# Skewed rows in place of margins: where a PE-bound transformer kernel lays its matmul operands in SBUF

## The chip, the cores and the metric

The kernel runs on one core of a Trainium2 chip. The metric is the time of one execution in microseconds of device time. The engines named here are PE (TensorE: matmuls, and its weight loads as PEld), ACT (ScalarE), DVE (VectorE), POOL (GpSimd) and SP (SyncE), whose queue issues the DMAs.

## The reference

A trunk of two post-norm layers on 256 positions of width 2048, in f32. Each layer is: an input projection; a token mixer (multi-scale causal pooling in layer 0, causal differential attention with partial rotary in layer 1) beside a 4-head cross-attention into 256 memory tokens; one output projection of both; a layernorm; a gated FFN (2 x 5632 wide) with a causal depthwise conv of width 3; a layernorm. Cut to what matters:

```python
for i in range(DEPTH):                      # DEPTH = 2
    h = x @ w_in                            # 2048 -> 2048 (layer 0), 2048 -> 5120 (layer 1)
    mix = pool_mixer(h, ...) if i % 2 == 0 else rmsnorm(diff_attention(h, ...))
    mem_o = mem_attention(q_mem, mem, mem_w_kv[i])         # kv = mem @ w_kv
    y = concatenate([mix, mem_o], axis=-1) @ w_out[i]
    x = layernorm(ALPHA * x + y, ln1_g[i], ln1_b[i])
    hc = causal_conv3(x @ w_up)                            # 2048 -> 11264
    f = (silu(hc[..., :D_FF]) * hc[..., D_FF:]) @ w_down   # 5632 -> 2048
    x = layernorm(ALPHA * x + f, ln2_g[i], ln2_b[i])
```

## The kernel before, in words

Every large product is made from three fp32r matmuls: each operand is split into a rounded part (hi) and the rest (lo), and `product3` (L1384 to L1386) adds hi x hi, hi x lo and lo x hi in PSUM.

The unit of work is a granule: 128 rows of a weight matrix by 512 columns. SP loads four granules at a time into `raw` (four slots). For each granule ACT writes `w_hi` from `raw` (L457), DVE writes `w_lo` = `raw` - `w_hi` (L807), and PE uses both. `w_hi` and `w_lo` have eight rows of 512 elements, taken in turn, so row = granule number modulo 8. The activations lie transposed in `xT` (16 k-tiles, each 256 hi and then 256 lo elements) and, for the down projection, in `act` (44 such tiles); `memT` and `dT` have the same form in earlier stages.

There are two kinds of granule. In a features granule (`features_granule`: memory keys, pool input, the FFN's up projection) the weights are stationary, 128 columns at a time, and the activations move: 12 matmuls of 256 columns. In a tokens granule (`tokens_granule`: output projections, attention input, down projection) the activations are stationary and the weights move: 6 matmuls of 512 columns, and in the last chunk some of 256 columns. So in a features granule the moving stream reads `xT` while the next weight load reads `w_hi` or `w_lo`, and in a tokens granule it is the other way round. The loops run over chunks of 512 output columns, within a chunk over pieces of four granules. The FFN's loops are hardware loops; the rest is written out.

The first granules of some stages are split ahead into buffers of their own inside the region of the activations (`up_head_w_hi`, `diff_head_w_hi`, `last_w_hi` and their lo), with unskewed rows of 512.

Tensors are laid out in SBUF in the order in which the program names them, each starting at a multiple of 32 bytes of its partition. The tensors of a region overlay each other by stage: `xT` comes first in each, then `act`, or what the stage needs. Two unused tensors, `split_margin` (64 bytes, ahead of `raw`) and `moving_margin` (192 bytes, ahead of the regions), only push what follows them. With every row a multiple of 512 bytes, the distance from a row of `w_hi` or `w_lo` to a tile of `xT`, `act`, `memT` or `dT`, taken modulo 512 bytes, is then the same everywhere:

```python
    sb("split_margin", [P, SPLIT_MARGIN])
    raw = sb("raw", [P, SLOTS, PIECE * CHUNK])
    w_hi = sb("w_hi", [P, HALVES * PIECE, CHUNK], F32R)
    w_lo = sb("w_lo", [P, HALVES * PIECE, CHUNK], F32R)
    x_tok = sb("x_tok", [P, TT, D])
    conv = sb("conv", [P, 2, 2, 512])
    gb = sb("gb", [P, 2, CHUNK])
    sb("moving_margin", [P, MOVING_MARGIN])
```

Of the kernel before, what the change touches and what calls it, by code (L numbers as in the profile page):

```python
# [15 lines left out]
F32 = mybir.dt.float32  # L16
F32R = mybir.dt.float32r
I32 = mybir.dt.int32
ALU = mybir.AluOpType
ACT = mybir.ActivationFunctionType  # L20
AX = mybir.AxisListType

P = 128
DEPTH = 2
S = 256
TT = S // P
D = 2048
KT = D // P
MEM_HEADS = 4
MEM_W = 512  # L30
MIX = D - MEM_W
MIX_T = MIX // P
# [4 lines left out]
HEADS = 12  # L37
# [4 lines left out]
FF_T = D_FF // P  # L42
CHUNK = 512
PIECE = 4
SLOTS = 4
HALVES = 2
SPLIT_MARGIN, MOVING_MARGIN = 16, 48
FF_CHUNKS = D_FF // CHUNK
DIFF_W = 3 * MIX + MEM_W

# [10 lines left out]
PAD = max(WINDOWS)  # L61
# [105 lines left out]
def build(nc, a):  # L167
    ctx = ExitStack()

    def sb(name, shape, dt=F32, stack=ctx):  # L170
        return stack.enter_context(nc.sbuf_tensor(name, shape, dt))

    def sem(name):
        return ctx.enter_context(nc.semaphore(name))


    sb("split_margin", [P, SPLIT_MARGIN])
    raw = sb("raw", [P, SLOTS, PIECE * CHUNK])
    w_hi = sb("w_hi", [P, HALVES * PIECE, CHUNK], F32R)
    w_lo = sb("w_lo", [P, HALVES * PIECE, CHUNK], F32R)  # L180
    x_tok = sb("x_tok", [P, TT, D])
    conv = sb("conv", [P, 2, 2, 512])
    gb = sb("gb", [P, 2, CHUNK])
    sb("moving_margin", [P, MOVING_MARGIN])

    def region(name, parts):

        stack = ExitStack()
        made = [sb(f"{name}_{n}", shape, dt, stack) for n, shape, dt in parts]
        stack.close()  # L190
        return made

    split_x = ("xT", [P, KT, 2, S], F32R)

    xT, act = region("ffn", [split_x, ("act", [P, FF_T, 2, S], F32R)])
    _, kvbuf, qmT0, memT, mem_raw, x_raw = region("memory", [
        split_x, ("kv", [P, 8, 512], F32), ("qmT", [P, MEM_HEADS, S], F32), ("memT", [P, KT, 2, S], F32R),
        ("mem", [P, KT, S], F32), ("x", [P, KT, S], F32)])

    _, _, _, dT, pool_h, pool_a, pool_b, probs0 = region("pool", [  # L200
        split_x, ("kv", [P, 8, 512], F32), ("qmT", [P, MEM_HEADS, S], F32), ("dT", [P, MIX_T, 2, S], F32R),
        ("h", [P, 4, PAD + S], F32), ("a", [P, 4, PAD + S], F32), ("b", [P, 4, PAD + S], F32),
        ("probs", [P, 2, TT, S], F32)])
    _, h_tok, qkT, qmT1, kv1, probs1, scores, square, rot = region("diff", [
        split_x, ("h_tok", [P, TT, DIFF_W], F32), ("qkT", [P, HEADS, 2 * S], F32), ("qmT", [P, MEM_HEADS, S], F32),
        ("kv", [P, 4, 512], F32), ("probs", [P, 2, TT, S], F32),
        ("scores", [P, TT, 2, S], F32), ("square", [P, 2 * TT, P], F32), ("rot", [P, 4, 128], F32)])
    held_split = [(f"w_{x}", [P, PIECE, CHUNK], F32R) for x in ("hi", "lo")]
    _, _, up_hi, up_lo = region("up_head", [split_x, ("act", [P, FF_T - 2 * PIECE, 2, S], F32R)] + held_split)
    _, diff_hi, diff_lo = region("diff_head", [split_x] + held_split)  # L210
    out_gb, last_hi, last_lo = region("last", [("gb", [P, 2, D], F32)] + held_split)
    sb("regions", [P, (KT + FF_T) * 2 * S])

    table = sb("table", [P, DEPTH, TABLE])
    ident = sb("ident", [P, P])
    mask = sb("mask", [P, P])
# [18 lines left out]
    pos_i = sb("pos_i", [P, TT], I32)  # L235
    trig = sb("trig", [P, 7, TT, ROPE_HALF])

    acc = ctx.enter_context(nc.psum_tensor("acc", [P, 8, 512], F32))
    kv1_dram = nc.dram_tensor("kv1_dram", [P, 4, 512], F32, kind="Internal").ap()
    qmT = (qmT0, qmT1)  # L240
    probs = (probs0, probs1)
    kv = (kvbuf, kv1)
# [23 lines left out]
    s_kv = Stream(None, 4, 4)  # L266
# [14 lines left out]
    hi_made = sem("hi_made")  # L281
# [163 lines left out]
    def _(act_e):  # L445
        def hi_granule(st, c, k, j):
            if j == 0:
                act_e.wait_ge(piece_loaded[k % SLOTS], st.loaded(c, k))
            hi, _ = split_place(st, c, k, j)
            free = st.split_free(c, k, j)  # L450
            if st in split_head and isinstance(c, int) and (c, k) == (0, 0):
                free = s_down0.granule(3, 2, 0) if st is s_diff else s_out[0 if st is s_up0 else 1].used(0)
            if st is s_down1 and isinstance(c, int) and (c, k) == (3, st.pieces - 1):
                free = s_up1.used(2 * FF_CHUNKS - 1)
            if not (isinstance(free, int) and free <= 0):
                act_e.wait_ge(granule_used, free)
            nc.scalar.activation(hi, raw[:, k % SLOTS, j * CHUNK:j * CHUNK + st.width],  # L457
                                 ACT.Copy).then_inc(hi_made, 1)
# [106 lines left out]
        def kv_out(c):  # L565
            act_e.wait_ge(granule_used, s_kv.used(c))
            b = 2 * (c % 2)
            nc.scalar.activation(kvbuf[:, 2 * c:2 * c + 2, :], acc[:, b:b + 2, :], ACT.Copy).then_inc(kv_evacuated, 1)


        def mem_hi(lo, hi):
            for part, loaded in zip(MEM_PARTS, mem_loaded):
                if part[0] == lo:
                    act_e.wait_ge(loaded, 16)
            nc.scalar.activation(memT[:, lo:hi, 0, :], mem_raw[:, lo:hi, :], ACT.Copy).then_inc(hi_split["mem"], 1)

        def x_hi(b):
            if b % 2 == 0:
                act_e.wait_ge(x_loaded[b // 2], 16)
            nc.scalar.activation(xT[:, 2 * b:2 * b + 2, 0, :], x_raw[:, 2 * b:2 * b + 2, :], ACT.Copy).then_inc(hi_split["x"], 1)  # L580

        for n in range(16):
            c, k = n // 4, n % 4
            for j in range(PIECE):
                i = PIECE * n + j
                if i < 2:
                    mem_hi(i, i + 1)
                elif i < KT and i % 2 == 0:
                    mem_hi(i, i + 2)
                if i < SINGLES:  # L590

                    act_e.wait_ge(granule_loaded[i], 16)
                    nc.scalar.activation(w_hi[:, s_kv.split_at(k, j), :], raw[:, k, j * CHUNK:(j + 1) * CHUNK], ACT.Copy).then_inc(hi_made, 1)
                else:
                    hi_granule(s_kv, c, k, j)
                if 8 <= n and j == 1:
                    x_hi(n - 8)
                if c > 0 and k == 0 and j == 3:
                    kv_out(c - 1)
                if (n, j) == (13, 0):  # L600
                    act_e.wait_ge(ident_made, 2)
                    nc.scalar.activation(ident_r[:, :], ident[:, :], ACT.Copy).then_inc(rounded, 1)
                    nc.scalar.activation(mask_r[:, :], mask[:, :], ACT.Copy).then_inc(rounded, 1)
                if (n, j) == (15, 1):
                    act_e.wait_ge(trig_arg, 1)
                    nc.scalar.activation(trig[:, 0:2, :, :].rearrange("p a t n -> p (a t n)"),
                                         trig[:, 2:4, :, :].rearrange("p a t n -> p (a t n)"), ACT.Sin).then_inc(trig_made, 1)
# [16 lines left out]
        for n in range(16):  # L624
            c, k = n // 4, n % 4
# [28 lines left out]
        for l in range(DEPTH):  # L654
# [118 lines left out]
            last = FF_CHUNKS - 1  # L773
# [1012 lines left out]
```

## Time and profile before

| | |
|---|---|
| median of 3 runs | 2147.19 us (2145.54 to 2148.54) |
| the profiled execution: time, span | 2145.54 us, 2143.7 us |
| instructions | 39882, of them 14652 matmuls |
| PE, PEld | 2115.2 us (99%), 1947.3 us (91%) |
| DVE, ACT | 1377.7 us (64%), 1118.6 us (52%) |
| POOL | 2.2 us |
| DMA | 408.81 MB, 54.6% of 16 engines' time |
| granted TensorE clock, mean | 0.994 |

The time is that of a whole execution; the span runs from its first to its last instruction. Busy times are unions of the engine's instructions. A matmul's busy time includes the drain of its pipeline, which overlaps the next one, so the pace of PE is read from the starts of successive matmuls or from how many fall in a stretch, and not from the mean duration of one.

### The profile page before, as it was taken

How to read it: one execution, taken by the hardware profiler on the slowest of the kernel's cores; microseconds unless marked ns; L12 is line 12 of the kernel's file. 1: busy time of each engine (PE TensorE's matmuls, PEld its weight loads, DVE VectorE, ACT ScalarE, POOL GpSimd, SP SyncE). 2: the span in 40 equal slices, each digit the busy share in tenths (PEclk: the TensorE clock that was granted, in tenths of full speed). 3: DMA queues.
4: the chain of work that ended last, by engine and by line, in shares of the span. 5: the costliest groups of instructions: out<-in, count | busy, mean ns of one | idle time of the engine just before them, and what ended most of it. 6: DMA issues, size and time to landing. Idle time of an engine off the chain costs nothing.

```text
span 2143.7 us, 39882 instructions
## 1 busy us (share of the span) xinstructions
PE 2115.2 (99%) x14652; PEld 1947.3 (91%) x14652; DVE 1377.7 (64%) x2505; ACT 1118.6 (52%) x2105; POOL 2.2 (0%) x11
## 2 busy tenths in 40 slices
PE   9999999999999999999999999999999999999997
PEld 8999889999999998889787888899999999988886
DVE  5667666767666675455666558676767666665556
ACT  5654555545555554445555556465556455554442
POOL 0000000000000000000000000000000000000000
PEclk9999999999999999999999999999999999999999
DMA  9654646565555555555454454645565555466552
GB/s 340 236 168 157 220 154 214 201 213 176 204 179 204 177 210 178 183 208 181 166 180 167 156 177 152 218 152 187 186 221 180 210 178 202 157 252 213 185 190 98
DMA packets 203970, 408.81 MB, mean 191 GB/s; under 512 B 7792, under 2 KB 9584, under 8 KB 203120
## 3 DMA queue, kind: packets, MB, share of 16 engines
q1 hardware_dynamic: 203888, 407.71, 54.6%
q8 instruction: 52, 0.85, 0.2%
q14 instruction: 30, 0.25, 0.0%
HBM read 404.53 MB, written 3.15 MB: 190 GB/s over the span
## 4 chain that ended last, share of the span: by engine, by line
PE 93%; DVE 5%; ACT 1%; issue 1%; DMA 0%; ACTq 0%; DVEq 0%; SPq 0%
PE acc L1386 30%; PE acc L1384 30%; PE acc L1385 30%; DVE w_lo L807 1%; PE acc L1498 0%; PE acc L1665 0%; ACT w_hi L457 0%; DVE x_tok L954 0%; PE acc L1639 0%; PE acc L1545 0%; PE acc L1563 0%; DVE x_tok L957 0%; PE acc L1669 0%; PE acc L1708 0%; DVE conv L995 0%
## 5 line engine op out<-in xcount | busy, mean ns | idle before, releaser
L807 DVE TENSOR_TENSOR w_lo<-raw,w_hi 128x512 fp32r<-128x512 f32 (+1 forms) x1468 | 950.4, 687 | 413.3 <-ACT w_hi L457 408.1
L457 ACT ACTIVATE w_hi<-raw 128x512 fp32r<-128x512 f32 x1460 | 849.8, 627 | 435.2 <-PE acc L1386 426.4
L1384 PE MATMUL acc<-ffn_xT,w_hi 128*128 128x256 f32 x3040 | 844.5, 278 | 1.7 <-DVE w_lo L807 1.7
L1386 PE MATMUL acc<-ffn_xT,w_lo 128*128 128x256 f32 x3040 | 841.1, 277 | 0.0
L1385 PE MATMUL acc<-ffn_xT,w_hi 128*128 128x256 f32 x3040 | 841.1, 277 | 0.0
L1384 PEld LDWEIGHTS acc<-ffn_xT,w_hi 128*128 128x128 f32 x3040 | 572.4, 188 | 3.2 <-DVE w_lo L807 2.8
L1385 PEld LDWEIGHTS acc<-ffn_xT,w_hi 128*128 128x128 f32 x3040 | 570.7, 188 | 0.2
L1386 PEld LDWEIGHTS acc<-ffn_xT,w_lo 128*128 128x128 f32 x3040 | 570.7, 188 | 0.0
L995 DVE SCALAR_TENSOR_TENSOR conv<-acc,table,conv 128x255 f32<-128x255 f32 (+1 forms) x352 | 153.6, 478 | 238.8 <-ACT conv L552 226.9
L1386 PE MATMUL acc<-w_hi,ffn_act 128*128 128x512 f32 (+1 forms) x780 | 287.6, 369 | 0.0
L1385 PE MATMUL acc<-w_lo,ffn_act 128*128 128x512 f32 (+1 forms) x780 | 286.3, 367 | 0.0
L1384 PE MATMUL acc<-w_hi,ffn_act 128*128 128x512 f32 (+1 forms) x780 | 283.9, 364 | 0.0
L1384 PE MATMUL acc<-w_hi,ffn_xT 128*128 128x512 f32 (+1 forms) x600 | 233.3, 389 | 0.9 <-DVE ffn_xT L828 0.9
L1386 PE MATMUL acc<-w_hi,ffn_xT 128*128 128x512 f32 (+1 forms) x600 | 228.7, 381 | 0.0
L1385 PE MATMUL acc<-w_lo,ffn_xT 128*128 128x512 f32 (+1 forms) x600 | 227.0, 378 | 0.0
L552 ACT ACTIVATE conv<-acc,table 128x256 f32<-128x256 f32 x176 | 85.1, 564 | 219.1 <-PE acc L1386 219.1
L1385 PEld LDWEIGHTS acc<-w_lo,ffn_act 128*128 128x128 f32 x780 | 146.4, 188 | 26.9
L1384 PEld LDWEIGHTS acc<-w_hi,ffn_act 128*128 128x128 f32 x780 | 146.4, 188 | 25.7
L1386 PEld LDWEIGHTS acc<-w_hi,ffn_act 128*128 128x128 f32 x780 | 146.6, 188 | 22.8
L1386 PEld LDWEIGHTS acc<-w_hi,ffn_xT 128*128 128x128 f32 x600 | 112.7, 188 | 21.8
L1384 PEld LDWEIGHTS acc<-w_hi,ffn_xT 128*128 128x128 f32 x600 | 112.8, 188 | 21.0 <-DVE ffn_xT L828 1.8
L1385 PEld LDWEIGHTS acc<-w_lo,ffn_xT 128*128 128x128 f32 x600 | 112.9, 188 | 20.5
(222 smaller groups left out, 1155.2 us busy)
## 6 DMA issues: line engine op xcount, KB each, us to landing
raw<-in_ffn_w_up SPq DMA_DIRECT2D x176, 1024.0 KB, 4.9
raw<-in_ffn_w_down SPq DMA_DIRECT2D x88, 1024.0 KB, 5.1
raw<-in_diff_w_in SPq DMA_DIRECT2D x40, 1024.0 KB, 5.1
raw<-in_w_out SPq DMA_DIRECT2D x32, 1024.0 KB, 5.1
raw<-in_pool_w_in SPq DMA_DIRECT2D x16, 1024.0 KB, 5.3
raw<-in_mem_w_kv SPq DMA_DIRECT2D x14, 1024.0 KB, 11.5
gb<-in_ln_g SPq DMA_DIRECT2D x12, 256.0 KB, 5.2
gb<-in_ln_b SPq DMA_DIRECT2D x12, 256.0 KB, 6.8
```

Source lines behind the costliest of these rows:

```text
L457: nc.scalar.activation(hi, raw[:, k % SLOTS, j * CHUNK:j * CHUNK + st.width], ACT.Copy).then_inc(hi_made, 1)
L552: ins = nc.scalar.activation(conv[:, s, b, f * S:(f + 1) * S], acc[:, 2 * s + b, f * S:(f + 1) * S], ACT.Identity, bias=table[:, l, bass.d ...
L807: nc.vector.tensor_tensor(lo, raw[:, k % SLOTS, j * CHUNK:j * CHUNK + st.width], hi.bitcast(F32), ALU.subtract).then_inc(lo_made, 1)
L995: ins = nc.vector.scalar_tensor_tensor(to, acc[:, 2 * s + b, f * S:(f + 1) * S - lag], table[:, l, bass.ds(col, 1)], to, ALU.mult, ALU.add)
L1384: pe.matmul(out, w[0], x[0], start=start, stop=False, skip_group_check=True)
L1385: pe.matmul(out, w[0], x[1], start=False, stop=False, skip_group_check=True)
L1386: return pe.matmul(out, w[1], x[0], start=False, stop=stop, skip_group_check=True)
```

## The change

Both margins are gone. A row of `w_hi` and `w_lo` is 16 elements (64 bytes) longer, and a k-tile of `xT` 8 elements (32 bytes) longer; the added elements are never read or written. `xT` becomes a view of the first 512 elements of each of its rows. The rows of `act`, `memT`, `dT` and of the head buffers stay as they were. The regions are moved behind the small tensors (`table` to `trig`), and the placeholder `regions` is dropped. No instruction is added, removed or moved.

```diff
-SPLIT_MARGIN, MOVING_MARGIN = 16, 48
+W_SKEW, X_SKEW = 16, 8
...
-    sb("split_margin", [P, SPLIT_MARGIN])
     raw = sb("raw", [P, SLOTS, PIECE * CHUNK])
-    w_hi = sb("w_hi", [P, HALVES * PIECE, CHUNK], F32R)
-    w_lo = sb("w_lo", [P, HALVES * PIECE, CHUNK], F32R)
+    w_hi = sb("w_hi", [P, HALVES * PIECE, CHUNK + W_SKEW], F32R)
+    w_lo = sb("w_lo", [P, HALVES * PIECE, CHUNK + W_SKEW], F32R)
     x_tok = sb("x_tok", [P, TT, D])
     conv = sb("conv", [P, 2, 2, 512])
     gb = sb("gb", [P, 2, CHUNK])
-    sb("moving_margin", [P, MOVING_MARGIN])
...
-    split_x = ("xT", [P, KT, 2, S], F32R)
-    xT, act = region("ffn", [split_x, ("act", [P, FF_T, 2, S], F32R)])
...
-    sb("regions", [P, (KT + FF_T) * 2 * S])
-
     table = sb("table", [P, DEPTH, TABLE])
...
     trig = sb("trig", [P, 7, TT, ROPE_HALF])
 
+    split_x = ("xT", [P, KT, 2 * S + X_SKEW], F32R)
+
+    x_rows, act = region("ffn", [split_x, ("act", [P, FF_T, 2, S], F32R)])
+    xT = x_rows[:, :, 0:2 * S].rearrange("p k (h s) -> p k h s", h=2)
...
-                    nc.scalar.activation(w_hi[:, s_kv.split_at(k, j), :], raw[:, k, j * CHUNK:(j + 1) * CHUNK], ACT.Copy).then_inc(hi_made, 1)
+                    nc.scalar.activation(w_hi[:, s_kv.split_at(k, j), 0:CHUNK], raw[:, k, j * CHUNK:(j + 1) * CHUNK], ACT.Copy).then_inc(hi_made, 1)
```

## Rows read from the trace of the kernel before

**Rows 1.** The page: engines, granted clock, and the chain that ended last.

```profile
PE 2115.2 (99%) x14652; PEld 1947.3 (91%) x14652; DVE 1377.7 (64%) x2505; ACT 1118.6 (52%) x2105; POOL 2.2 (0%) x11
PEclk9999999999999999999999999999999999999999
PE 93%; DVE 5%; ACT 1%; issue 1%; DMA 0%; ACTq 0%; DVEq 0%; SPq 0%
```

**Rows 2.** Waits of ACT and DVE: total us, times, longest us.

```profile
ACT w_hi L457 <- PE acc L1386: 426.4, 553, 6.3
DVE w_lo L807 <- ACT w_hi L457: 408.1, 461, 6.2
```

**Rows 3.** Groups by form: count, busy us, mean ns, idle before by releaser.

```profile
L1384 PE MATMUL acc<-ffn_xT,w_hi 128*128 128x256 f32 x3040 | 844.5, 278 | 1.7 <-DVE w_lo L807 1.7
...
L1384 PE MATMUL acc<-w_hi,ffn_act 128*128 128x512 f32 x612 | 237.5, 388 | 0.0
L1384 PE MATMUL acc<-w_hi,ffn_xT 128*128 128x512 f32 x536 | 215.6, 402 | 0.9 <-DVE ffn_xT L828 0.9
...
L1384 PE MATMUL acc<-w_hi,ffn_act 128*128 128x256 f32 x168 | 46.4, 276 | 0.0
...
L1384 PE MATMUL acc<-memory_memT,w_hi 128*128 128x256 f32 x128 | 36.4, 285 | 1.2 <-DVE w_lo L807 1.2
...
L1386 PE MATMUL acc<-w_hi,memory_memT 128*128 128x512 f32 x64 | 25.2, 394 | 0.0
```

**Rows 4.** Line L1384 by operands: duration min/median/max ns, first and last start.

```profile
L1384 PE MATMUL acc<-ffn_xT,w_hi x3040: 276/276/469, 95.6 to 1888.9; 128*128 128x256 f32 x190
...
L1384 PE MATMUL acc<-w_hi,ffn_act x780: 276/388/390, 786.4 to 2127.8; 128*128 128x512 f32 x153, 128*128 128x256 f32 x42
...
L1384 PE MATMUL acc<-pool_dT,w_hi x36: 276/281/386, 193.2 to 206.2; 128*128 128x256 f32 x36
...
L1384 PE MATMUL acc<-ffn_xT,up_head_w_hi x24: 283/283/415, 301.7 to 1410.2; 128*128 128x256 f32 x24
```

**Rows 5.** Timeline of PE in the up projection's loop: start us, duration us.

```profile
559.93 0.28 PE L1384 MATMUL acc<-ffn_xT,w_hi 128*128 128x256 f32 x1
...
561.29 0.28 PE L1384 MATMUL acc<-ffn_xT,w_hi 128*128 128x256 f32 x1
```

**Rows 6.** Stretches, PE alone: two up projections, two slower ones; columns: length, busy (matmuls), clock.

```profile
335.00:370.00 35.00, 35.00 (x302) 1.00 0.56 192
...
375.00:770.00 395.00, 394.22 (x3473) 1.00 0.55 192
1465.00:1495.00 30.00, 30.00 (x257) 1.00 0.75 246
1500.00:1885.00 385.00, 384.49 (x3387) 1.00 0.55 194
```

**Rows 7.** Timeline of PE near the end: 256-column matmuls on w_hi and w_lo.

```profile
2123.83 0.28 PE L1386 MATMUL acc<-w_hi,ffn_act 128*128 128x256 f32 x1
...
2128.07 0.28 PE L1386 MATMUL acc<-w_hi,ffn_act 128*128 128x256 f32 x1
```

**Rows 8.** Timeline of PE: features matmuls whose weights are in the head buffer.

```profile
305.30 0.28 PE L1384 MATMUL acc<-ffn_xT,up_head_w_hi 128*128 128x256 f32 x1
...
306.26 0.28 PE L1386 MATMUL acc<-ffn_xT,up_head_w_lo 128*128 128x256 f32 x1
```

**Rows 9.** Timeline of PE in the down projection: 512-column matmuls from w_hi and w_lo.

```profile
899.67 0.39 PE L1384 MATMUL acc<-w_hi,ffn_act 128*128 128x512 f32 x1
...
901.05 0.39 PE L1384 MATMUL acc<-w_hi,ffn_act 128*128 128x512 f32 x1
```

**Rows 10.** Stretches: busy us (instructions) of PE, PEld, DVE, ACT, POOL; clock, DMA.

```profile
600.00:700.00 100.00, 100.00 (x884) 100.00 (x884) 63.82 (x114) 51.68 (x95) 0.00 (x0) 1.00 0.58 202
...
800.00:900.00 100.00, 100.00 (x439) 82.05 (x438) 52.14 (x79) 44.22 (x71) 0.00 (x0) 1.00 0.52 184
...
1900.00:2000.00 100.00, 100.00 (x438) 82.04 (x438) 54.36 (x83) 46.52 (x75) 0.00 (x0) 1.00 0.59 210
```

**Rows 11.** Timeline of PE in the last chunk: 512-column matmuls from the last buffers.

```profile
2120.95 0.39 PE L1386 MATMUL acc<-last_w_hi,ffn_act 128*128 128x512 f32 x1
...
2122.31 0.39 PE L1386 MATMUL acc<-last_w_hi,ffn_act 128*128 128x512 f32 x1
```

More of the change, by code:

```diff
@@ L183, in build @@
     gb = sb("gb", [P, 2, CHUNK])
-    sb("moving_margin", [P, MOVING_MARGIN])
[L186 to L191, printed above, removed]
-    split_x = ("xT", [P, KT, 2, S], F32R)
-    xT, act = region("ffn", [split_x, ("act", [P, FF_T, 2, S], F32R)])
[L196 to L211, printed above, removed]
-    sb("regions", [P, (KT + FF_T) * 2 * S])
     table = sb("table", [P, DEPTH, TABLE])
@@ L236, in build, with region @@
     trig = sb("trig", [P, 7, TT, ROPE_HALF])
+    def region(name, parts):
+        stack = ExitStack()
+        made = [sb(f"{name}_{n}", shape, dt, stack) for n, shape, dt in parts]
+        stack.close()
+        return made
+    split_x = ("xT", [P, KT, 2 * S + X_SKEW], F32R)
+    x_rows, act = region("ffn", [split_x, ("act", [P, FF_T, 2, S], F32R)])
+    xT = x_rows[:, :, 0:2 * S].rearrange("p k (h s) -> p k h s", h=2)
+    _, kvbuf, qmT0, memT, mem_raw, x_raw = region("memory", [
+        split_x, ("kv", [P, 8, 512], F32), ("qmT", [P, MEM_HEADS, S], F32), ("memT", [P, KT, 2, S], F32R),
+        ("mem", [P, KT, S], F32), ("x", [P, KT, S], F32)])
+    _, _, _, dT, pool_h, pool_a, pool_b, probs0 = region("pool", [
+        split_x, ("kv", [P, 8, 512], F32), ("qmT", [P, MEM_HEADS, S], F32), ("dT", [P, MIX_T, 2, S], F32R),
+        ("h", [P, 4, PAD + S], F32), ("a", [P, 4, PAD + S], F32), ("b", [P, 4, PAD + S], F32),
+        ("probs", [P, 2, TT, S], F32)])
+    _, h_tok, qkT, qmT1, kv1, probs1, scores, square, rot = region("diff", [
+        split_x, ("h_tok", [P, TT, DIFF_W], F32), ("qkT", [P, HEADS, 2 * S], F32), ("qmT", [P, MEM_HEADS, S], F32),
+        ("kv", [P, 4, 512], F32), ("probs", [P, 2, TT, S], F32),
+        ("scores", [P, TT, 2, S], F32), ("square", [P, 2 * TT, P], F32), ("rot", [P, 4, 128], F32)])
+    held_split = [(f"w_{x}", [P, PIECE, CHUNK], F32R) for x in ("hi", "lo")]
+    _, _, up_hi, up_lo = region("up_head", [split_x, ("act", [P, FF_T - 2 * PIECE, 2, S], F32R)] + held_split)
+    _, diff_hi, diff_lo = region("diff_head", [split_x] + held_split)
+    out_gb, last_hi, last_lo = region("last", [("gb", [P, 2, D], F32)] + held_split)
     acc = ctx.enter_context(nc.psum_tensor("acc", [P, 8, 512], F32))
```

## The prediction

> **What bounds the kernel now.** I read the page first, then the groups by form, the waits, the busy times by stretch, and last the timeline of single matmuls, where the answer lies. The page says that PE is busy 99% of the span, at full granted clock but for short spots, and that 93% of the chain that ended last is PE [rows 1]. The waits say the same from the other side: ACT stands 426.4 us waiting for PE to give back a row of `w_hi`, and DVE 408.1 us for ACT behind it [rows 2]. So nothing counts here but how fast PE issues matmuls, and that has to be read from their starts, since their durations overlap.
>
> The groups give the numbers of matmuls on `w_hi` and `w_lo`. Each row stands for one of the three lines of `product3`. Of 256 columns there are 3040 on `xT`, 168 on `act`, 128 on `memT` [rows 3], 36 on `dT` [rows 4], and 64 more on `xT` in the last chunks of the output projections (600 less the 536 of 512 columns, counting by form): 3436, times three 10,308. Of 512 columns: 612 + 536 + 64 = 1212, times three 3636 [rows 3].
>
> Their pace depends on the place of the operands:
>
> - 256 columns, operands in the common buffers, loop of the up projection: 12 matmuls in 561.29 - 559.93 = 1.36 us, 113.3 ns each [rows 5]. The 395 us of one whole up projection have 3473 matmuls, some 113.8 ns each with its small stops [rows 6].
> - The same kind in other stretches, unbroken: 36 in 2128.07 - 2123.83 = 4.24 us, 117.8 ns [rows 7]. The stretch 1465:1495 has 257 in 30 us, about 117.8 ns once the two or three that only reach into it are taken off [rows 6]. PE holds one of two steady paces at the same addresses. It holds, with short breaks, in about 150:215, 313:368, 1455:1500 and 2121:2128 (335:370 has 302 in 35 us, partly the faster one [rows 6]): some 170 us, 1400 matmuls. That count is an estimate.
> - 256 columns, weights in the head buffer: 8 in 306.26 - 305.30 = 0.96 us, 120.0 ns [rows 8], and the modelled duration is 283 ns on all but a few, where the common buffers have 276 [rows 4].
> - 512 columns, common buffers: 6 in 901.05 - 899.67 = 1.38 us [rows 9]; by the counts of 439 and 438 in 100 us, less 1.7, 229 ns each [rows 10]. From `last_w_hi`: 6 in 1.36 us, 226.7 ns [rows 11].
>
> ACT and DVE come and go beside these matmuls (44 to 64 of each 100 us, [rows 10]), and the steady pace doesn't move with them. It moves with which pair of buffers the moving stream and the weight load under it read.
>
> **The distances.** I name by D the distance from the start of the weight load's row to the start of the moving row, modulo 512 bytes; sizes are from the declarations. Before: from `w_hi` to `xT` are 3 x 16384 + 8192 + 4096 + 192 = 61,632 bytes, so D = 192 in a features granule, and 320 (its negative) in a tokens granule. The head and last buffers are whole multiples of 2048 behind `xT`, so D = 0. Hence D = 192 gives 113.3 or 117.8 ns, D = 0 gives 120.0; at 512 columns D = 320 gives 229, D = 0 gives 226.7.
>
> After: from `w_hi` to `xT` are 2 x 16896 + 16384 + 8192 + 4096, and 8544 of small tensors (each rounded up to 32) = 71,008 bytes, so 352. In tile kt it is D = 352 + 32 kt - 64 (kt mod 8), or that plus 256 where a stage starts on the other half of the rows. Over the 16 tiles it takes each multiple of 32 below 512 once. Taken modulo 128, four tiles have 64 (as 192 and 320 before), four have 0 (as the head buffers), eight have 32 or 96, which no matmul of the trace has. `act` and `memT` have unskewed rows, so there D = 160 + 64 r for tokens (or its negative for features), always one of the unknown kind. That 128 bytes is the period I read by is a choice: it is the smallest that keeps 0 apart from 192 and 320.
>
> **The sum.** No instruction comes or goes, so all of it is pace times count.
>
> Features and other 256-column matmuls: today's mean is 113.3 + 1400 x 4.5 / 10,308 = 113.9 ns. The quarter at 64 stays at 113.9. The quarter at 0 goes to 120.0 [rows 8]. The half without a row is bounded by the two ends of what the trace shows, 113.3 and 120.0; being between the two known places, I take the middle, 116.7. Mean 116.8, so +2.9 x 10,308 = +30 us; with the unknown half at 113.3, +12 us, at 120.0, +47 us.
>
> Tokens, 3636 matmuls: between 226.7 [rows 11] and 229 at the known places; the middle for all, -1.2 x 3636 = -4 us; at 226.7 for all -8 us. The upper bound is the slowest of the three lines now: durations run from 388 ns (L1384) to 394 (L1386) [rows 3], so the slowest lies some 3 ns above the mean of 229; 232 for all gives +11 us.
>
> What costs nothing: the writes of ACT and DVE into rows that now start 64 bytes apart, and of the DMAs into `raw`, which moves by 64 bytes. The cover is the 426 and 408 us in which they wait [rows 2]; in the stretch 600:700 DVE would have to go from 64 to near 100 of 100 us before PE waited [rows 10]. If that cover were gone, each 1% of DVE's 1378 us would cost 14 us. I leave out a gain or loss from the few matmuls on head buffers (under 1 us).
>
> Sum: 2145.5 (the profiled execution, 1.8 above its span) + 30 - 4 = 2171.5; that execution was 1.65 below the median. I say 2171. The likeliest case's own range goes from +12 - 8 = +4 to +47 + 11 = +58: 2150 to 2204.
>
> One form at one clock takes 113.3 ns at one place and 120.0 at another [rows 5, 8]. A rule of the Trainium skill speaks against that, and so against any change of pace: "TensorE: Matmul & The Clock Gate", Part 2, says that PE has two independent SBUF read ports, and that loading the next weights takes no read bandwidth from the running matmul. By that rule the sum would be 0 us in place of +26. The trace does not agree with it.
>
> **The rivals.**
>
> *No change, 2147, 0.15.* The place matters only within one buffer pair, or the pace locks whatever the distance. For it: two steady paces at the same D [rows 5, 7], so D is not all. Against: the pace leaves 120 for 113 or 118 as soon as the head buffer is done, in both layers, and all 24 matmuls of L1384 there are at 283 or over [rows 4].
>
> *Faster, 2120 to 2142, 0.27.* One mechanism: a distance that changes with each granule never lets the streams settle in the slow lock, and the weight load under a 512-column matmul costs no more than it does under one of 256 columns. For it: at 2.4 GHz 256 columns are 106.7 ns and 512 are 213.3, so a matmul with one weight load under it loses 6.7 ns in the first kind and 13 to 16 ns in the second [rows 5, 10], and there may be room. Price: the slow lock gone, -0.6 x 10,308 = -6 us, and 512 columns at 226.7, -8 us: 2131. If the second kind lost only 6.7 ns too, 220.0, it would be -33 us in place of -8; half of that gives some 2123. It decides from the point where the 256-column mean stays under 114.7 ns (-8 us then pays for +0.8 x 10,308). Against: 120.0 at D = 0, which a quarter of the tiles now have, and that a sweep over all places can hardly beat the best of them, which 113.3 looks like.
>
> *Slower than the forecast's range, over 2204, 0.05.* The odd multiples of 32 start in the middle of 64 bytes, and a stream that begins so may cost more than any in the trace. At 122 ns for the half it is +60 us or more. Nothing in the trace has such a start.
>
> **How the numbers follow.** Two runs of this kernel can be told apart from about 0.2%, 4.3 us; the three runs span 3.0. The forecast (slower, 2150 to 2204) gets 0.53, no change 0.15, faster 0.27, far slower 0.05. With that the signs are 0.58 slower, 0.15 same, 0.27 faster. The range runs from 2131, the faster case's nearer price, to 2200: left out are about half of the faster case's lower part and the tail above, 0.08 and 0.07.
>
> **What would show it.** Matmuls of 256 columns in the up projection at more than one pace within one chunk, changing with the k-tile: near 113 at some, 120 at tiles where D is a multiple of 128, and a count below 884 per 100 us in the stretches (861 at a mean of 116.8). Counts of 437 to 441 per 100 us in the down projection. ACT's wait for PE longer by what PE loses, and the same durations at L457 and L807. Wrong: one steady pace all over (the distance has no part), the 0-tiles at 113 (the period is not 128, or absolute places count), or DVE and ACT slower.

## The result: 2.35% slower

The changed kernel takes 2197.32 us (median of 4 runs, 2196.35 to 2198.31) against 2146.7 us (4 runs, 2145.54 to 2148.54): a ratio of 1.0235, 95% interval 1.0218 to 1.0253, so +50.6 us. The profiled executions give 2196.57 us (span 2194.8) and 2145.54 us (span 2143.7).

From the page of the changed kernel, the lines that answer to [rows 1]:

```profile
PE 2166.7 (99%) x14652; PEld 1986.1 (90%) x14652; DVE 1380.2 (63%) x2505; ACT 1120.9 (51%) x2105; POOL 2.2 (0%) x11
PEclk9999999999999999999999999999999999999999
PE 96%; DVE 2%; ACT 0%; DMA 0%; issue 0%; SPq 0%; DVEq 0%; ACTq 0%
```

The counts are the same, DVE and ACT do the same work in the same time to 0.2%, and the mean granted clock is 0.996 where it was 0.994, so the clock has no part in it. All of the 51 us is PE's. The waits (as [rows 2]) say that ACT and DVE only stand longer behind it, 464.1 us for 426.4:

```profile
ACT w_hi L453 <- PE acc L1382: 464.1, 570, 6.4
DVE w_lo L803 <- ACT w_hi L453: 444.0, 481, 6.4
```

Busy time by stretch, the same first stretch as in [rows 6] (all engines here, PE first) and the one of [rows 10]:

```profile
375.00:770.00 395.00, 395.00 (x3347) 394.97 (x3346) 258.01 (x456) 208.03 (x384) 0.00 (x0) 1.00 0.57 189
600.00:700.00 100.00, 100.00 (x850) 100.00 (x849) 61.88 (x112) 52.15 (x97) 0.00 (x0) 1.00 0.55 183
```

In 395 us of the up projection PE now starts 3347 matmuls and not 3473: some 118.1 ns each and not 113.8. Adding up the times from each matmul's start to the next over the whole trace, the fp32r matmuls of 256 columns take 1240.3 us where they took 1201.3 (+39.0), those of 512 columns 865.6 where they took 853.0 (+12.6), and all others 75.0 for 75.6. That is the whole difference of the spans. The 512-column part shows in the down projection, where 100 us have 430 matmuls and not 439 ([rows 10]):

```profile
830.00:930.00 100.00, 100.00 (x430) 1.00 0.53 185
```

The timeline of PE in the up projection of layer 0 shows tiles 3, 4, 5 and 6 of one chunk, twelve matmuls each. The rows at 518.27, 519.69, 521.11, 522.49 and 523.90 are the first matmuls of tiles 3 to 7; those at 521.80 and 522.14 lie inside tile 5:

```profile
518.27 0.28 PE L1380 MATMUL acc<-ffn_xT,w_hi 128*128 128x256 f32 x1
...
519.69 0.28 PE L1380 MATMUL acc<-ffn_xT,w_hi 128*128 128x256 f32 x1
...
521.11 0.28 PE L1380 MATMUL acc<-ffn_xT,w_hi 128*128 128x256 f32 x1
...
521.80 0.28 PE L1380 MATMUL acc<-ffn_xT,w_hi 128*128 128x256 f32 x1
...
522.14 0.28 PE L1380 MATMUL acc<-ffn_xT,w_hi 128*128 128x256 f32 x1
...
522.49 0.28 PE L1380 MATMUL acc<-ffn_xT,w_hi 128*128 128x256 f32 x1
...
523.90 0.28 PE L1380 MATMUL acc<-ffn_xT,w_hi 128*128 128x256 f32 x1
```

Tiles 3 and 4 take 1.42 us, tile 5 takes 1.38, tile 6 again 1.41. Only inside tile 5 does PE reach the old pace: 3 matmuls in 522.14 - 521.80 = 0.34 us, 113.3 ns. Averaged over 19 chunks of layer 0, by the distance D of the tile (now modulo 256; tiles 8 to 15, whose D is 256 bytes on, repeat tiles 0 to 7 to within 0.1 ns where PE waits for nothing, so 256 is a period of it):

```
tile   0      1      2      3      4      5      6      7
D      96     64     32     0      224    192    160    128
ns     120.1  117.9  117.9  118.9  118.3  114.7  117.8  119.0
```

One place of eight is the good one, and it is the one that both margins had fixed for all granules.

### The profile page after: what moved, and what is told of

Its sections match the earlier page's. It is cut to its first block, busy times and chain, and to the rows that moved or that the text cites. A ratio compares the mean times of both kernels' runs of the same rounds, so it can differ in the third digit from the quotient of the medians.

```text
span 2194.8 us, 39882 instructions
## 1 busy us (share of the span) xinstructions
PE 2166.7 (99%) x14652; PEld 1986.1 (90%) x14652; DVE 1380.2 (63%) x2505; ACT 1120.9 (51%) x2105; POOL 2.2 (0%) x11
## 4 chain that ended last, share of the span: by engine, by line
PE 96%; DVE 2%; ACT 0%; DMA 0%; issue 0%; SPq 0%; DVEq 0%; ACTq 0%
PE acc L1380 31%; PE acc L1381 31%; PE acc L1382 31%; PE acc L1494 0%; PE acc L1661 0%; DVE w_lo L803 0%; PE acc L1635 0%; PE acc L1541 0%; PE acc L1559 0%; PE acc L1665 0%; PE acc L1704 0%; DMA raw<-in_mem_w_kv 0%; DVE x_tok L1349 0%; DVE x_tok L1353 0%; PE acc L1673 0%
## 5 line engine op out<-in xcount | busy, mean ns | idle before, releaser
L453 ACT ACTIVATE w_hi<-raw 128x512 fp32r<-128x512 f32 x1460 | 852.2, 627 | 471.2 <-PE acc L1382 464.1
L1380 PE MATMUL acc<-ffn_xT,w_hi 128*128 128x256 f32 x3040 | 854.6, 281 | 0.0
L1381 PE MATMUL acc<-ffn_xT,w_hi 128*128 128x256 f32 x3040 | 853.1, 281 | 0.0
L1382 PE MATMUL acc<-ffn_xT,w_lo 128*128 128x256 f32 x3040 | 852.5, 280 | 0.0
L1382 PE MATMUL acc<-w_hi,ffn_act 128*128 128x512 f32 (+1 forms) x780 | 289.4, 371 | 0.0
L1380 PE MATMUL acc<-w_hi,ffn_act 128*128 128x512 f32 (+1 forms) x780 | 289.1, 371 | 0.0
```

The source lines that it names most:

```text
L1380: pe.matmul(out, w[0], x[0], start=start, stop=False, skip_group_check=True)
L1381: pe.matmul(out, w[0], x[1], start=False, stop=False, skip_group_check=True)
L1382: return pe.matmul(out, w[1], x[0], start=False, stop=stop, skip_group_check=True)
```

## The experiments

Three theories went into the first four kernels: the pace is a function of D; a change of D from granule to granule costs; starts at odd multiples of 32 bytes cost.

**flat_d64**, a constant distance of 64:

```diff
-SPLIT_MARGIN, MOVING_MARGIN = 16, 48
+SPLIT_MARGIN, MOVING_MARGIN = 16, 16
```

> No skew anywhere, the kernel before with its second margin cut from 192 to 64 bytes: the moving xT lies 64 bytes (modulo 256) behind the weights' row in every features granule. Theory 1 (the pace is a function of the distance D modulo 256 alone): the 256-column matmuls of the up projection go at 117.9 ns, as tiles 1 and 9 of the changed kernel do, so +42 us from them, and the 512-column ones, at D = 192, anywhere from 227 to 235 ns: 2181 to 2211 us. Theory 2 (what costs is that D changes from granule to granule, and 64 is as good as 192 and 320): 113.3 ns and some 2147 us. Theory 3 (the starts at odd multiples of 32 cost): also 2147 us, there are none.

Measured: 2189.38 us (2182.92 and 2195.84), ratio 1.0208 (1.0166 to 1.0250); paces 117.8 and 233.3 ns in the trace, which is of the longer of the two runs; why they lie 13 us apart stays open. No skew, no odd start, nothing that changes from granule to granule, and most of the loss is there. 64 is not as good as 192.

**flat_d0**, the second margin gone:

```diff
-SPLIT_MARGIN, MOVING_MARGIN = 16, 48
+SPLIT_MARGIN, MOVING_MARGIN = 16, 0
...
-    sb("moving_margin", [P, MOVING_MARGIN])
```

> No skew, second margin taken away: D = 0 everywhere. Theory 1: 120 ns for 256 columns (+63 us) and 226.7 ns for 512 (-8 us), as from the head and last buffers before: 2202 us. Theories 2 and 3 (a constant distance with 64-byte starts locks at 113.3): 2139 to 2147 us.

Measured: 2195.64 us, ratio 1.0237 (1.0213 to 1.0262); 120.0 ns and 226.7 ns, the two paces of the head and last buffers before ([rows 8], [rows 11]), now all through the kernel. The distance theory foresaw both.

**shift32**, everything 32 bytes on, D kept:

```diff
-SPLIT_MARGIN, MOVING_MARGIN = 16, 48
+SPLIT_MARGIN, MOVING_MARGIN = 24, 48
```

> The kernel before with its first margin 32 bytes longer: all matmul operands start at an odd multiple of 32 bytes, D stays 192. Theory 1: same paces, 113.3 and 229 ns, 2147 us. Theory 3: every matmul pays what the odd starts cost, 2190 us or more.

Measured: 2146.47 us, ratio 1.0014 (0.9982 to 1.0045); 113.3 and 228.9 ns. At this distance, starts at odd multiples of 32 cost nothing. That theory falls.

**skew64_d192**, both rows skewed alike so that D stays (edit of the changed kernel):

```diff
-W_SKEW, X_SKEW = 16, 8
+W_SKEW, X_SKEW = 16, 16
...
+    sb("region_margin", [P, 24])
+
     def region(name, parts):
```

> The changed kernel with xT rows 64 bytes longer in place of 32, and a 96-byte margin ahead of the regions: rows of weights and of xT now move on together, so D stays at 192 in every features granule although both are skewed. Theory 1: 113.3 ns in the features granules and 229 in the 512-column ones on xT; the stationary act is not skewed, so its granules take four different distances, at 227 to 235 ns: 2144 to 2158 us. Theory 3: like theory 1, since all starts are multiples of 64. If skewed rows cost by themselves, over 118 ns and 2190 us.

Measured: 2178.68 us, ratio 1.0162 (1.0141 to 1.0183). This missed its expectation. With D at 192 in every features granule the tiles alternate between two paces. Timeline of PE, first matmuls of tiles 2, 3 and 4:

```profile
512.39 0.28 PE L1382 MATMUL acc<-ffn_xT,w_hi 128*128 128x256 f32 x1
...
513.76 0.28 PE L1382 MATMUL acc<-ffn_xT,w_hi 128*128 128x256 f32 x1
...
515.18 0.28 PE L1382 MATMUL acc<-ffn_xT,w_hi 128*128 128x256 f32 x1
```

1.37 us and 1.42 us, on average 114.7 and 117.8 ns a matmul. Inside the faster tile the steady pace is 113.3 ns, so these are the two paces that the kernel before has at this same distance ([rows 5], [rows 7]), the faster one with a slow start and end of each granule. There it settles in the fast one within the loop; here it changes at each granule's end. What differs at that point is one pair: under the last matmul of a granule the first weights of the next row are loaded, and with a 64-byte skew that row lies at another distance, 192 - 64 = 128. That this pair throws the streams over is argued from the place, not shown.

The next four complete the curve; the first is also one part of the change alone.

**move_only**, the changed kernel without its skews (D = 96):

```diff
-W_SKEW, X_SKEW = 16, 8
+W_SKEW, X_SKEW = 0, 0
```

> The changed kernel without its skews: the margins are gone and the regions lie behind the small tensors, which alone puts xT and act at a constant D = 96. Theory 1 (the pace is a function of D modulo 256): 120.0 ns for 256 columns, as tiles 0 and 8 of the changed kernel have on average, and 233 ns for 512 (D = 160 there): some 2145 + 55 + 15 = 2215 us, slower than the whole change. Boundary theory (most of the loss comes from the last matmul of each granule, under which a row at another distance is loaded, and any constant distance but 0 and 64 locks at 113.3): 2147 to 2160 us.

Measured: 2219.11 us, ratio 1.0346 (1.0329 to 1.0363); 120.0 and 234.3 ns. Dropping the margins and moving the regions costs more than the whole change. In that layout the skews, which spread D over all eight places, win 22 us back. The boundary theory of the expectation, by which any constant distance but 0 and 64 would run at 113.3 ns, falls with it.

**flat_d128**, **flat_d32**, **flat_d224**, and in the last group **flat_d160**: the kernel before with `MOVING_MARGIN` 32, 8, 56 and 40.

```diff
-SPLIT_MARGIN, MOVING_MARGIN = 16, 48
+SPLIT_MARGIN, MOVING_MARGIN = 16, 32
```

> No skew, second margin 128 bytes: D = 128 for both kinds of granule. Theory 1: 119.0 ns for 256 columns (tiles 7 and 15 of the changed kernel), 232.8 for 512: some 2203 us. Boundary theory: 113.3 ns.

> No skew, second margin 32 bytes: D = 32, for 512 columns 224. Theory 1: 117.9 ns (tiles 2 and 10 of the changed kernel) and 233.2: some 2193 us. Boundary theory: 113.3 ns.

> No skew, second margin 224 bytes: D = 224, for 512 columns 32. Theory 1: 118.3 ns (tiles 4 and 12 of the changed kernel) and 233.3: some 2197 us. Boundary theory: 113.3 ns.

> No skew, second margin 160 bytes: D = 160, the last of the eight places, for 512 columns 96. Distance theory: 117.8 ns (tiles 6 and 14 of the changed kernel) and about 235: some 2195 us.

Measured: 2210.94 us (one run), 2187.84 us (one run), 2199.05 us (one run), and 2203.51 us, ratio 1.0276 (1.0255 to 1.0296). The expectations had their paces from single tiles of the changed kernel and miss these times by 2 to 9 us, either way. All four hold a repeating or nearly repeating pattern, all are slow. The stretch 500:700 of each kernel's trace, PE alone, counts the matmuls of 256 columns in 200 us; first the kernel before (D = 192):

```profile
500.00:700.00 200.00, 200.00 (x1767) 1.00 0.57 199
```

flat_d0:

```profile
500.00:700.00 200.00, 200.00 (x1669) 1.00 0.57 188
```

flat_d32:

```profile
500.00:700.00 200.00, 200.00 (x1715) 1.00 0.55 190
```

flat_d64:

```profile
500.00:700.00 200.00, 200.00 (x1700) 1.00 0.56 189
```

move_only (D = 96):

```profile
500.00:700.00 200.00, 200.00 (x1669) 1.00 0.53 182
```

flat_d128:

```profile
500.00:700.00 200.00, 200.00 (x1669) 1.00 0.54 186
```

flat_d160:

```profile
500.00:700.00 200.00, 200.00 (x1687) 1.00 0.57 189
```

flat_d224:

```profile
500.00:700.00 200.00, 200.00 (x1692) 1.00 0.54 189
```

and the changed kernel, where all eight follow each other:

```profile
500.00:700.00 200.00, 200.00 (x1696) 1.00 0.57 189
```

From the starts, in ns (512 columns stand at the distance of their own moving row from the weight load's, the negative of the other):

```
D             0      32     64     96     128    160    192    224
256 columns   120.0  116.7  117.8  120.0  120.0  118.5  113.3  118.3
512 columns   226.7  233.1  228.9  233.3  232.9  234.3  233.3  233.3
```

The mean of the upper row is 118.1 ns; the changed kernel's eight tiles average 118.1. The mean of the lower row over 32, 96, 160 and 224, which are the places of the stationary `act` after the change, is 233.5; the changed kernel's granules on `act` average 233.6. So the constant-distance kernels give the changed one's mean paces. Tile by tile they do not: the changed kernel's tiles lie up to 1.4 ns above the upper row (tile 5 at 114.7 for 113.3) and up to 1.1 below it (tile 3 at 118.9 for 120.0). These differences cancel in the mean over all places. In skew64_d192, whose features granules all stand at the good place, nothing cancels them, and their mean is 116.2 ns in place of 113.3.

**w_skew_only** and **x_skew_only**, each skew alone, both margins kept:

```diff
-    w_hi = sb("w_hi", [P, HALVES * PIECE, CHUNK], F32R)
-    w_lo = sb("w_lo", [P, HALVES * PIECE, CHUNK], F32R)
+    w_hi = sb("w_hi", [P, HALVES * PIECE, CHUNK + 16], F32R)
+    w_lo = sb("w_lo", [P, HALVES * PIECE, CHUNK + 16], F32R)
...
```

```diff
-    split_x = ("xT", [P, KT, 2, S], F32R)
+    split_x = ("xT", [P, KT, 2 * S + 8], F32R)
...
+    xT = x_rows[:, :, 0:2 * S].rearrange("p k (h s) -> p k h s", h=2)
...
-    sb("regions", [P, (KT + FF_T) * 2 * S])
+    sb("regions", [P, (KT + FF_T) * 2 * S + 8 * KT])
```

> The kernel before, margins kept, with the rows of w_hi and w_lo 64 bytes longer and nothing else. D goes through 192, 128, 64 and 0 from granule to granule. Distance theory, by the constant-distance runs: (113.3 + 120.0 + 117.8 + 120.0)/4 = 117.8 ns for 256 columns and (228.9 + 232.8 + 233.3 + 226.7)/4 = 230.4 for 512: some 2147 + 38 + 5 = 2190 us. If instead the two skews only cost together, 2147 us.

> The kernel before, margins kept, with the k-tiles of xT 32 bytes longer and nothing else. Over eight tiles D takes every multiple of 32 below 256; act, memT and dT stay at 192. Distance theory: about 118 ns for 256 columns on xT; the 512-column ones on act stay at 228.9: some 2147 + 38 + 5 = 2190 us. If instead the two skews only cost together, 2147 us.

Measured: 2192.17 us, ratio 1.0222 (1.0205 to 1.0239), and 2186.45 us, ratio 1.0198 (1.0181 to 1.0215). Either costs nearly what the whole change costs, since either takes most granules away from 192. The w skew's four tiles run at 114.5, 118.2, 117.9 and 120.3 ns. With the x skew the granules on `act` keep their 228.9 ns, as expected, and its one tile in eight at D = 192 no longer reaches 113.3: it stays at 117.7.

**fine_d208**, a place between two of the eight:

```diff
-SPLIT_MARGIN, MOVING_MARGIN = 16, 48
+SPLIT_MARGIN, MOVING_MARGIN = 16, 56
...
-    w_hi = sb("w_hi", [P, HALVES * PIECE, CHUNK], F32R)
+    w_hi_rows = sb("w_hi", [P, HALVES * PIECE * CHUNK + 64], F32R)
+    w_hi = w_hi_rows[:, 4:4 + HALVES * PIECE * CHUNK].rearrange("p (r n) -> p r n", n=CHUNK)
...
```

(`w_lo` likewise.)

> No skew; w_hi and w_lo start 16 bytes later in their tensors and the second margin is 224 bytes, so D = 208, between two of the eight places, for 512 columns 48. If the pace follows D smoothly: 115 to 116 ns and about 231, some 2170 us. If D = 192 is only the nearest grid point to a better place, under 113.3 ns and a kernel faster than before.

Measured: 2223.35 us (2215.16 and 2231.54), ratio 1.0368 (1.0321 to 1.0415). Both readings were wrong: it is the slowest of all. In layer 0 the 256-column matmuls alternate between 130 and 117 ns, 123.3 on average, in layer 1 they hold 117.8, and the two runs differ by 16 us. Its stretch:

```profile
500.00:700.00 200.00, 200.00 (x1624) 1.00 0.53 175
```

Its layers thus differ at one and the same distance. Whether the place 208 is bad or the start at an odd multiple of 16 bytes, this one kernel does not tell apart. D = 176 and the other odd multiples of 16 were not tried, nor was `act` at a distance of its own. By the table that could give (228.9 - 226.7) x 1836 = 4 us for the 512 columns on `act`, and would cost (120.0 - 113.3) x 504 = 3 us for the 256-column ones of its last chunks. No version tried beats the kernel before.

## Why the prediction was wrong

The direction, the engine, and the reason (pace times count, set by the distance from the weight load to the moving stream) held, and 2197 lies inside the stated range. The size did not: the sum had +26 us, and +51 came. Two of its terms were mis-sized, and together they make up the 25 us missing: the 512-column term by 17 us (-4 forecast, +12.6 measured), the 256-column term by 9 us (+30 forecast, +39.0 measured). Point by point:

- **That D is read modulo 128 failed.** The prediction took 128 bytes as "the smallest that keeps 0 apart from 192 and 320", and so gave a quarter of the tiles, those with D at 64 modulo 128, today's 113.9 ns. The period is 256 at the least: flat_d64 stands at 117.8 and the kernel before at 113.3. Only one tile in eight is at the good place, and even that one starts each granule slow (114.7). The two tiles of this quarter average 116.3, worth some +6 us.
- **The quarter at 0, priced at 120.0,** came out by its two places: 120.0 at D = 0 and 120.0 at D = 128 where the distance is constant; in the changed kernel, with only twelve matmuls to settle in, 118.9 and 119.0.
- **The half without a row, 116.7 as the middle of 113.3 and 120.0:** the curve gives 116.7, 120.0, 118.5 and 118.3, mean 118.4. With the first point this makes 118.1 in place of 116.8. The term was +30 us and measured +39.0; it stayed inside its bounds of +12 and +47. From the 113.9 that the prediction started at, 118.1 would be +43 us; the start was 0.4 ns low, as the trace before has 114.3 for these matmuls, those that waited left out. The count of 861 per 100 us given as a sign was off too: that stretch stood at 113.3 and not at the mean, so 116.8 makes it 858, and 850 came.
- **The 512 columns were the larger miss, in sign too:** -4 us forecast, +12.6 measured, above the bound of +11. The prediction took the two known places for the ends, 226.7 and 229. They are the two best of the eight; the other six lie at 233 to 234. The slowest line of `product3` at one place (232) was no bound for another place.
- **What costs nothing** held: DVE 1380.2 us for 1377.7, ACT 1120.9 for 1118.6, both waiting more.
- **No change** fell with the first result. Constant distances alone move this kernel by 3.5% (move_only). **Faster** had one part that held in the changed kernel: its tiles at D = 192 take 114.7 ns in every chunk, also early in each layer, where the kernel before stands at 117.8. It does not hold for every changing distance, as in w_skew_only the first tile of a chunk, at 192, stands at 118.0 in four of 21 chunks of layer 0 and at 114.1 in the others; and the other places cost more than this gave. **Far slower by odd starts** fell with shift32. The rule of the Trainium skill ("TensorE: Matmul & The Clock Gate", Part 2) that loading the next weights takes no read bandwidth from the running matmul gave 0 us; these runs do not agree with it for fp32r operands, by 113.3 ns at one distance and 120.0 at three others.

The mistake is one of sampling: the trace before showed two places, and the prediction took them for the ends of the whole curve. For 256 columns they are its ends, but most of the other places lie near the slow one; for 512 columns both are at its fast end.

## What to carry to other kernels

When two streams are tuned against each other by address, the rows of the tuned kernel show its good places only; the untried ones should be given a price that may lie above the worst row, not one between the two that are known. A skew that sweeps through all places gives about their mean, so it helps a layout at a bad constant place (2219 to 2197 us here) and harms one at the best (2147 to 2197 us). Fix the distance from the stationary to the moving rows, and measure it at the eight multiples of 32 bytes before anything else.

## What the runs showed of the hardware

- For fp32r matmuls of 256 columns, each with its own weight load, the pace depends on the distance between the two operands in the partition, modulo 256 bytes as far as the eight places tried tell: 113.3 ns at 192 and 116.7 to 120.0 elsewhere. For 512 columns it is 226.7 at 0, 228.9 at 64 and 232.9 to 234.3 elsewhere. So no one distance is best for both forms. That the partner of the moving stream is the weight load under it is read from what runs at that time, and from w_skew_only and x_skew_only, where moving either operand's rows alone changes the pace; no run takes the load away, and why some distances are slower stays open.
- Shifting both operands together by 32 bytes changes neither pace nor time (2146.47 us against 2145.99).
- At 192 there are two lasting paces, 113.3 and 117.8 ns, at the same addresses; what picks one of them is not shown. At some places there are repeating patterns of six matmuls, such as 117, 125, 116, 123, 118, 121 ns at D = 96.
- ACT and DVE work beside PE half to two thirds of the time and hardly move these paces: in flat_d0 9035 of the 9120 matmuls of 256 columns on `xT` start exactly 120 ns before the next one.
